# Causal mask of the attention: VectorE's minimum on the probabilities in place of a mask product on TensorE

### What is the reference?

```python
h = RMSNorm(x) * (1 + scale1(c)) + shift1(c)
z = h @ w_in                      # u | v | q_lat | kv_lat | k_pe | gates
...
s = jnp.einsum('bqhd,bkhd->bhqk', qb, k).astype(jnp.float32) * scale
causal = key_pos[None, :] <= q_pos[:, None]
s = jnp.where(causal[None, None], s, -1e30)
p = jax.nn.softmax(s, axis=-1).astype(v.dtype)
return jnp.einsum('bhqk,bkhd->bqhd', p, v)
...
merged = sigmoid(g_a) * y_a + sigmoid(g_b) * y_b
x = x + gate1 * rmsnorm(merged @ w_out)
# second sub-layer: gated MLP with a causal depthwise convolution
```

### What was edited?

The third product of a diagonal score tile is gone, so that the score group ends with the rotary product. After the exponential VectorE takes, in place, the minimum of the 128x128 diagonal square of the probabilities (bf16) and a constant that is 3e38 where a key may be seen and 0 elsewhere. The product with the values of a diagonal tile waits for this minimum instead of for the exponential. VectorE, whose instructions run in order, does the minimum of tile k at its score step k+2, or at the step of the tile's value product if that comes first.

```diff
-    maskneg = sb("maskneg", [128, 128], BF16)
+    upper = sb("upper", [128, 128], BF16)
...
-                    ins = e.matmul(out[:, c0:512], lhsT=kpe_dup[:, ks], rhs=Qr[pr % 2][hd][:, qsl], start=False, stop=(i < 0))
-                    if i >= 0:
-                        ins = e.matmul(out[:, c0:c0 + 128], lhsT=ident[:, :], rhs=maskneg[:, :], start=False, stop=True)
+                    ins = e.matmul(out[:, c0:512], lhsT=kpe_dup[:, ks], rhs=Qr[pr % 2][hd][:, qsl], start=False, stop=True)
                     ins.then_inc(*group.inc("score", blk, k))
...
-                    e.wait_ge(*act_t.at("exp", blk, k))
+                    e.wait_ge(*(dve_t.at("causal", blk, k) if kb >= nkb - 4 else act_t.at("exp", blk, k)))
...
         def attention(blk):
+            diagonal = deque()
+
+            def causal(before):
+
+                while diagonal and diagonal[0][0] < before:
+                    k, c0 = diagonal.popleft()
+                    block = ptile[k % 6][:, c0:c0 + 128]
+                    e.wait_ge(*act_t.at("exp", blk, k))
+                    e.tensor_tensor(out=block, in0=block, in1=upper[:, :], op=ALU.min).then_inc(*dve_t.inc("causal", blk, k))
+
...
+                if what == "score":
+                    kb, nkb, k = step[3:]
+                    causal(k - 1)
+                    if kb >= nkb - 4:
+                        diagonal.append((k, 128 * (kb - nkb + 4)))
+                elif what == "attend":
+                    causal(step[5] + 1)
...
-                elif what == "score" and blk == 0:
-                    modulation(attention_group(h, t, step[3]))
+                elif what == "score":
+                    if blk == 0:
+                        modulation(attention_group(h, t, step[3]))
...
-        e.memset(m, 0.0).then_inc(*pool_c.inc("m"))
+        e.memset(m, 3.0e38).then_inc(*pool_c.inc("m"))
...
-        e.affine_select(out=m, in_=m, pattern=[[1, 128]], compare_op=ALU.is_ge, fill=-30000.0, base=0, channel_multiplier=-1).then_inc(
+        e.affine_select(out=m, in_=m, pattern=[[1, 128]], compare_op=ALU.is_ge, fill=0.0, base=0, channel_multiplier=-1).then_inc(
```

More of the change, by code:

```diff
@@ L1460, in pool_program @@
         e.tensor_copy(out=ident[:, :], in_=f).then_inc(*pool_c.inc("ident"))
-        e.memset(m, 0.0).then_inc(*pool_c.inc("m"))
+        e.memset(m, 3.0e38).then_inc(*pool_c.inc("m"))
         e.wait_ge(*pool_c.at("m"))
-        e.affine_select(out=m, in_=m, pattern=[[1, 128]], compare_op=ALU.is_ge, fill=-30000.0, base=0, channel_multiplier=-1).then_inc(
+        e.affine_select(out=m, in_=m, pattern=[[1, 128]], compare_op=ALU.is_ge, fill=0.0, base=0, channel_multiplier=-1).then_inc(
             *pool_c.inc("m_causal"))
         e.wait_ge(*pool_c.at("m_causal"))
-        e.tensor_copy(out=maskneg[:, :], in_=m).then_inc(*pool_c.inc("maskneg"))
+        e.tensor_copy(out=upper[:, :], in_=m).then_inc(*pool_c.inc("upper"))
         e.memset(halo[:, :, :], 0.0).then_inc(*pool_c.inc("halo"))
```

### What does the profiler show before the change?

One profiled execution on the slowest core, in us unless ns is written; L12 is line 12 of the kernel. 1 busy time (PEld: TensorE's weight loads), 2 busy tenths in 40 slices (PEclk: granted clock), 3 DMA queues, 4 the chain that ended last, 5 costly groups with the idle time before them and its releaser, 6 DMA issues.

```text
span 4470.1 us, 62482 instructions; the slowest of 8 cores (4456.4 to 4470.1 us)
## 1 busy us (share of the span) xinstructions
PE 4172.7 (93%) x22714; PEld 2028.7 (45%) x22714; DVE 1729.5 (39%) x3369; ACT 1434.4 (32%) x2656; POOL 113.3 (3%) x209
## 2 busy tenths in 40 slices
PE   0799998899989999999997999999999899999998
PEld 0344444554434444444443444566544444444444
DVE  0033436754356775520024113433212555555103
ACT  1332333430144444420042102666401444444101
POOL 0000000000000000000000000000000000000000
PEclk9899999999999999999998999999999899999999
DMA  9554754466574663334593332112233643333346
GB/s 201 103 99 92 166 116 90 100 136 113 101 188 76 113 113 76 75 70 78 118 203 92 78 78 55 37 40 69 74 78 78 182 80 78 78 78 71 72 100 169
DMA packets 55656, 448.98 MB, mean 100 GB/s; under 512 B 6176, under 2 KB 6208, under 8 KB 28352
## 3 DMA queue, kind: packets, MB, share of 16 engines
q0 software_dynamic: 25488, 328.22, 39.6%
q1 hardware_dynamic: 29872, 116.78, 8.1%
HBM read 726.99 MB, written 46.19 MB: 173 GB/s over the span
## 4 chain that ended last, share of the span: by engine, by line
PE 82%; DMA 9%; DVE 4%; issue 2%; ACT 2%; another core or an unknown queue 1%; DVEq 0%; SPq 0%; ACTq 0%; POOL 0%; POOLq 0%
PE ps L758 24%; PE ps L777 12%; PE ps L555 10%; PE ps L544 10%; PE ps L522 5%; PE ps L708 3%; PE ps L682 3%; PE ps L665 3%; PE ps L666 2%; PE ps L473 2%; DMA out<-sb_scr 2%; DMA sb_scr<-out 2%; PE ps L590 2%; PE ps L619 1%
## 5 line engine op out<-in xcount | busy, mean ns | idle before, releaser
L758 PE MATMUL ps<-sb_mrg,sb_wslot 128*128 128x512 bf16 x5632 | 1221.6, 380 | 5.5 <-DMA sb_wslot<-w_up 4.0
L758 PEld LDWEIGHTS ps<-sb_mrg,sb_wslot 128*128 128x128 bf16 x5632 | 551.6, 98 | 671.6 <-issue 12.0
L555 PE MATMUL ps<-sb_big,sb_wslot 128*128 128x512 bf16 x2048 | 464.5, 380 | 6.6 <-DVE sb_mrg L1231 6.6
L544 PE MATMUL ps<-sb_big,sb_wslot 128*128 128x512 bf16 x2048 | 462.9, 379 | 0.0
L777 PE MATMUL ps<-sb_wslot,sb_big 128*128 128x512 bf16 x2048 | 460.8, 379 | 0.0
L555 PEld LDWEIGHTS ps<-sb_big,sb_wslot 128*128 128x128 bf16 x2048 | 200.7, 98 | 249.7 <-issue 9.2
L777 PEld LDWEIGHTS ps<-sb_wslot,sb_big 128*128 128x128 bf16 x2048 | 200.4, 98 | 241.6
L544 PEld LDWEIGHTS ps<-sb_big,sb_wslot 128*128 128x128 bf16 x2048 | 200.0, 98 | 237.4
L908 ACT ACTIVATE sb_scr<-ps 128x512 f32<-128x512 f32 x128 | 76.4, 597 | 692.9 <-PE ps L544 680.0
L1410 DVE SCALAR_TENSOR_TENSOR sb_xtr<-sb_xtr,sb_cols 128x512 f32<-128x512 f32 x240 | 180.4, 752 | 261.3 <-ACT sb_xtr L1011 253.0
L949 ACT ACTIVATE sb_scr<-ps 128x512 bf16<-128x512 f32 (+3 forms) x428 | 224.1, 538 | 172.4 <-PE ps L666 79.0
(11 more groups left out here) (241 smaller groups left out, 4417.2 us busy)
## 6 DMA issues: line engine op xcount, KB each, us to landing
sb_wslot<-w_up POOLq DMA_DIRECT2D x44, 2048.0 KB, 13.5
sb_wslot<-w_ada POOLq DMA_DIRECT2D x24, 2048.0 KB, 25.9
sb_wslot<-w_down POOLq DMA_DIRECT2D x28, 1408.0 KB, 9.4
sb_wslot<-w_uv POOLq DMA_DIRECT2D x16, 2048.0 KB, 17.5
sb_wslot<-w_ag POOLq DMA_DIRECT2D x16, 2048.0 KB, 13.8
sb_wslot<-w_bg POOLq DMA_DIRECT2D x16, 2048.0 KB, 13.1
sb_scr<-x SPq DMA_DIRECT2D x24, 1024.0 KB, 7.1
sb_wslot<-w_out POOLq DMA_DIRECT2D x8, 2048.0 KB, 12.9
```

Of the source, the lines that this page charges most:

```text
L544: ins = e.matmul(pg, lhsT=wv[:, kc, 256 + oc * 128:256 + (oc + 1) * 128], rhs=h[:, :, kc, :], start=(kc == 0), stop=(kc == KC - 1))
L555: ins = e.matmul(py, lhsT=wv[:, g, oc * 128:(oc + 1) * 128], rhs=src, start=(g == 0), stop=(g == 15))
L758: ins = e.matmul(out, lhsT=wv[:, kc, c0:c0 + 128], rhs=mrg[:, kc, t * 512:(t + 1) * 512], start=(kc == 0), stop=(kc == KC - 1))
```

### How long did it take before?

| | |
|---|---|
| time, median of 3 | 4478.03 us (4476.68 to 4479.13) |
| profiled execution, its own time | 4471.61 us |
| its span, slowest core | 4470.1 us |
| TensorE matmul (PE) busy | 4172.7 us, 93% |
| TensorE weight load (PEld) busy | 2028.7 us, 45% |
| VectorE (DVE) busy | 1729.5 us, 39% |
| ScalarE (ACT) busy | 1434.4 us, 32% |
| chain that ended last | PE 82%, DMA 9%, DVE 4%, issue 2%, ACT 2% |

### What was expected?

TensorE was taken to set the pace in the second attention, VectorE to be busy and waited for in the first. Terms -14, +18 and +4 gave about +8 us, less replaced waits +6: 4484 us, range 4464 to 4514.

### Faster or slower?

Run time went up by 1.1%.

The changed kernel took 4529.26 us (median of four; the three undisturbed executions 4521.18, 4528.18 and 4530.34 us) against 4477.35 us before: a ratio of 1.0113, 95% interval 1.0095 to 1.0131, or about 51 us. Now and then an execution of any of these kernels, the one before too, is some 50 to 690 us longer, with one die at a lower clock; such disturbed executions count in the medians given here, which they move by 2.3 us at most, but not in the ratios and stage lengths.

A forecast was written before the change was run, and what follows sets the result against it.

The forecast's parts named there:

- Removed, the 256 products of 128 columns: On TensorE in both attentions: about 55 ns for each product, about 14 us saved, 7 in each block.
- The price of one minimum: On VectorE in both attentions: about 290 ns for 128 elements, 37 us for each block.
- VectorE's added load as such: First block's attention: the added minima lift VectorE from 78% to over 90% of its stretch.
- The waits of the first block: First attention: minima stand behind rope additions; one to two microseconds for each of eight pairs of heads, 18 us in all.
- The waits of the second block: Second attention: rope lies near the diagonal too, but VectorE has slack; 4 us of new waits against 7 saved.
- The clock: First block's attention: after a wait for VectorE, a 512-column product took 0.63 us instead of 0.38, at the lower clock.
- The other way out that the prediction named: First block: VectorE waits are the same backlog met earlier; nearly all 14 us remains, 4466 us; faster over 0.2%: 0.25.

### Why was the prediction wrong?

The forecast was 6 us slower, 4514 us at most; it came out 51 us slower. The main cause, shown by experiment: TensorE's value product of a diagonal tile now waits for VectorE's minimum. With the minima executed in the same places but waited for by nobody, the kernel took 4479.74 us, level with before (ratio 1.0003, 0.9992 to 1.0014); with the wait, 4529.26 us. The wait is long because VectorE's order puts the minimum behind the four operations that apply the rotary part for the next pair of heads (the rope operations), 2.76 us of work. That is shown by experiment for the second block, where most of the loss lies, and read from the trace for the first.

The parts, in stage lengths (median of the cores): before, the two attentions took 247.4 and 383.5 us. Without mask and minimum 241.0 and 377.6; with minima that nobody waits for 248.9 and 379.7; changed 264.6 and 409.2. What waits and clocks are given below is core 5's.

- Removed, the 256 products of 128 columns: forecast 14 us, measured 12.3. Right.
- The price of one minimum: forecast 290 ns, measured 220. It was extrapolated from an operation of 256 elements at 425 ns and an addition of 512 at 692 ns; the row of the addition shows only the type of the first input, bf16, while its second input is a float32 buffer in the code. An operation with two bf16 inputs in SBUF was not among the rows. The Trainium skill, in VectorE: DVE Perf Modes, section "The perf-mode tier table (the rule you actually need)", gives a two-tensor operation in bf16 in SBUF twice the rate of one in fp32; the 220 ns agree. An estimate from the formula that the Trainium skill gives for an fp32 addition (same page, section "The TRN2 errata — SBUF-src ops pay a fixed extra latency per instruction"), (elements + 151) / 0.96 ns, with the elements halved from 128 to 64 for that rate, is 224 ns. The error made the forecast slower than it would have been.
- VectorE's added load as such: in the first block, where it had been busy for 174 of 248 us, 7.9 us; in the second 2.1 us. The forecast had its share of the first block's stretch rise from 78% to over 90%; it rose to 79%, 31.8 of 40 us.
- The waits of the first block: forecast 18 us, load and waits together; measured 23.6 (7.9 + 15.7). The mechanism and the place were right, the size a little low. In the trace seven waits of about 2.35 us, 16 of 26 us in all, stand behind the rope operations; three of 1.6 us stand behind two pieces of the modulation, which the forecast had not named.
- The waits of the second block: forecast 4 us, measured 31.6 (2.1 + 29.5). This is the step that failed. The prediction saw that the rope operations lie near the diagonal there too and set them aside because "VectorE has slack". Slack is an average: VectorE was idle for 0.9 us right before the rope operations, and then held the minimum back for 2.8 us while TensorE had only about 0.9 us of work left, because the scores of the last diagonal tiles are short. The trace of the kernel before would have given it: four rope operations (0.69, 0.69 and 1.39 us) ahead of a minimum, once for each of seven pairs, against about 1 us from the first of them to the value product (L682) that now needs the minimum: about 2 us each, 14 in all; measured were 15.8 us in seven idles. One of the seven places, kernel before:

```profile
2888.42 0.69 DVE L1306 TENSOR_TENSOR sb_scr<-ps,sb_xtr 128x512 f32<-128x512 f32 x1 [0.97 <-PE ps L628]
...
2889.03 0.69 DVE L1307 TENSOR_TENSOR ps<-ps,sb_xtr 128x512 f32<-128x512 f32 x1
...
2889.25 0.22 PE L666 MATMUL ps<-sb_scr,sb_kpe_dup 128*128 128x128 bf16 x1
...
2889.36 0.39 PE L682 MATMUL ps<-sb_xtr,sb_scr 128*128 128x129 bf16 x4
...
2889.82 1.39 DVE L1311 TENSOR_TENSOR sb_big<-sb_scr,ps 64x512 bf16<-64x512 f32 x2
```

- The clock: the prediction knew from the first block that a product behind a wait took 0.63 us instead of 0.38, but gave no such term to the second block, which had run at a granted clock of 1.00. Six of its seven new idles of 2.25 us were followed by a stretch at half clock, 1.2 GHz, 20.5 us in all, which costs about 10 us (the mean of 0.97 over 409 us makes 12, but includes a stretch at the start of the stage). The run that brought the waiting minimum ahead of the rope operations bears this out: idles of 1.6 to 1.9 us, clock 1.00, 14.5 us gained, of which the shorter idles are 4.3. The idles and the half clock, less about 5 us of older waits for the rope that vanish, make about 21 of the 29.5 us; the rest is not attributed.

That the order is the cause and not the distance from exponential to value product was shown for the second block by moving its rope projections three steps ahead, away from the diagonal, and changing nothing else in the list of steps: the second attention fell from 409.2 to 381.6 us, below the 383.5 of before, and no wait for a minimum above 0.2 us was left. VectorE works its instructions off strictly in order, as the timeline shows: the exponential was done at 2896.26 us, VectorE was idle for 0.92 us up to 2897.70, and yet the minimum began at 2900.51, right behind the last rope operation. The Trainium skill says the same in TensorE: Matmul & The Clock Gate, in the paragraph on engine queue depths under "Architectural detail"; the trace agrees.

The other way out that the prediction named, that new waits in the first block only replace old ones, did not come about. The old waits for the rope's banks did vanish there, 10.3 us in the kernel before (L665 is the first product of a score, L1311 the rope addition):

```profile
PE ps L665 <- DVE sb_scr L1311: 5.9, 4, 1.5
PE ps L665 <- DVE sb_big L1311: 4.4, 3, 1.5
```

But they gave way to 26 us of waits for the minima, and the granted clock fell from 0.94 to 0.92. How the first block's 15.7 us divide between longer waits and clock was not tried by itself; with the pending minima done ahead of the rope operations it won back only 3.5 us, so the order alone doesn't settle it there. Some 5 us of the 51 are the wider spread of the cores, and stay open.

### What carries over to other kernels?

When work moves from a busy engine to an idle one, don't ask how idle that engine is, but what stands ahead of the new instruction in its order at the moment when somebody waits for it: list the two engines' steps side by side around one such place and add up the row times. Put the long operations of a shared engine where no consumer is close behind, here three steps away from the diagonal; that took back 28 us. And where a stage runs at full clock, price a new idle of TensorE at its length plus what the clock loses behind it: here about 10 us on 16.

### What did the hardware show beyond that?

On core 5, six of seven idles of 2.25 us, about 51 us apart in a stage that had run at full clock, were followed by half clock; seven of 1.6 to 1.9 us, one value product later, were followed by none. The length of an idle alone doesn't decide it: in the first block of the kernel before, a product behind an idle of 1.47 us took 0.63 us, half clock too. What else decides was not tried.

The minimum, two bf16 inputs in SBUF, took 220 ns for 128 columns, where the line through two operations with a float32 input (425 ns for 256 columns, 692 for 512) would give about 290.
